# Four banks for token transposes, one weight tile for two narrow projections, and subtractions in four pieces

### What is the reference?

```python
h = rmsnorm(x, g_norm[0])
(fq, fk, fv, ff, cq, ckv, kpe, hq, hf, hi, hg, ga, gb, gc) = jnp.split(h @ w_in, idx, axis=-1)
f_logf = jax.nn.log_sigmoid(ff.astype(jnp.float32) + b_fox.astype(jnp.float32))
q_m = mla_query(cq, pos, g_mla_q, w_mla_uq)
ckv_n = rmsnorm(ckv, g_mla_kv)
kpe_r = rope(kpe, pos)
...
o_fox = fox_prompt(fq, fk, fv, f_logf)
k_m, v_m = mla_keys_values(ckv_n, kpe_r, w_mla_ukv)
o_mla = mla_prompt(q_m, k_m, v_m, pos)
o_hg, hg_state = hgrn_prompt(hq, h_k, hi, h_logf)      # the recurrence
...
merged = (jax.nn.sigmoid(ga) * (o_fox.reshape(B, T, BRANCH_W) @ w_branch[0])
          + jax.nn.sigmoid(gb) * (o_mla.reshape(B, T, BRANCH_W) @ w_branch[1])
          + jax.nn.sigmoid(gc) * (o_hg.reshape(B, T, BRANCH_W) @ w_branch[2]))
x = x + rmsnorm(merged @ w_out, g_norm[1])
```

### What was edited?

The change has three parts. First, the pieces of `tokens` take turns in four banks (T, O, A0, A1) and not in two; the waits for the copies name four pieces accordingly, and the gate product "hi 2" of the recurrence comes behind its token transposes, on TensorE and on VectorE alike. Second, the slot of `ff` takes `kpe`'s 64 columns into its rows 64 to 127, so that one `gemm` gives both; ScalarE keeps the `kpe` rows in a tile of their own, SyncE's queue copies them later into both halves of the tile that the rotation reads, and `kpe`'s own slot and `gemm` are gone. Third, the subtraction of the four slots that GpSimd splits within the recurrence is done in four pieces of 256 columns. The rest of the diff, left out, repeats these waits at other places and adds the new semaphore and tile.

```diff
@@ weight_slots @@
-    w_in(C_FQ, 4, "fq"), w_in(C_FK, 4, "fk"), w_in(C_FF, 1, "ff"), w_in(C_FV, 4, "fv")
+    w_in(C_FQ, 4, "fq"), w_in(C_FK, 4, "fk")
+    s.append(("ff and kpe", 0, KT, C_FF, P - MLA_ROPE, [("ff", 0)]))
+    w_in(C_FV, 4, "fv")
     gates(0), branch(0)
     w_in(C_CQ, QT, "cq"), w_in(C_CKV, MT, "ckv")
-    s.append(("kpe", 0, KT, C_KPE, MLA_ROPE, [("kpe", 0)]))
     gates(1), branch(1)
@@ plan_layer @@
     def tokens(kind):
         for tb in range(TB + 1):
-            tr((kind, "tok", tb))
+            t.add(END_BANKS[tb % 4], (kind, "tok", tb))
...
-    gate("hi"), gate("hi 2")
+    gate("hi")
     tokens("hi")
+    gate("hi 2")
@@ load_slot @@
-            if matrix == "kpe":
-                sp.dma_start(dst[:, :, 0:MLA_ROPE], src).then_inc(raw_arrived[r], 16)
-                sp.dma_start(dst[:, :, MLA_ROPE:P], src).then_inc(raw_arrived[r], 16)
+            if matrix == "ff and kpe":
+                sp.dma_start(dst[:, :, 0:cols], src).then_inc(raw_arrived[r], 16)
+                sp.dma_start(dst[:, :, cols:P], source(l, matrix, row, kt, C_KPE, MLA_ROPE)).then_inc(raw_arrived[r], 16)
@@ sp_layer @@
+                if s == SLOT_OF["ckv", 1]:
+                    emptied(sp, ("br", 0, KT - 1)), emptied(sp, ("br", 0, KT - 2)), emptied(sp, ("ff", 0))
+                    for r in range(2):
+                        load(sp, R["kpe"][MLA_ROPE * r:MLA_ROPE * (r + 1), :], S["kpe_kept"][P - MLA_ROPE:P, :], "kpe")
@@ split_slot(pool, l, s, pieces=1) @@
-            nc.gpsimd.tensor_tensor(low, raw[:, at % RAW, :], high.bitcast(F32), ALU.subtract).then_inc(weights_split, 1)
+            width = KT * P // pieces
+            for c in (slice(j * width, (j + 1) * width) for j in range(pieces)):
+                ins = nc.gpsimd.tensor_tensor(low[:, c], raw[:, at % RAW, c], high[:, c].bitcast(F32), ALU.subtract)
+            ins.then_inc(weights_split, 1)
@@ pool_hgrn @@
-            split_slot(pool, l, SLOT_OF["gate", 2, HG_GATE])
+            split_slot(pool, l, SLOT_OF["gate", 2, HG_GATE], 4)
...
-                    split_slot(pool, l, SLOT_OF["gate", 2, HG_GATE + 1 + i // len(LEVELS)])
+                    split_slot(pool, l, SLOT_OF["gate", 2, HG_GATE + 1 + i // len(LEVELS)], 4)
@@ pe_mla @@
-            gemm(pe, ("kpe", 0), h_hi, h_lo)
             gate_product(pe, "kpe")
             stat(pe, 2)
-            emptied(pe, ("kpe", 0))
+            pe.wait_ge(DMA["kpe"], since(DMA["kpe"], 32))
             rot(pe, 0, kpe)
@@ pe_hgrn @@
-            gate_product(pe, "hi"), gate_product(pe, "hi 2")
+            gate_product(pe, "hi")
             emptied(pe, ("hi", 3)), emptied(pe, ("hi", 2))
             tokens(pe, "hi", [R["hviT"][:, n, :] for n in range(4)])
+            gate_product(pe, "hi 2")
             emptied(pe, ("hi", "tok", TB)), emptied(pe, ("hi", "tok", TB - 1))
+            emptied(pe, ("hi", "tok", TB - 2)), emptied(pe, ("hi", "tok", TB - 3))
@@ act_fox @@
+                new = slice(P - MLA_ROPE, P)
+                copy(both(S["kpe_kept"][new, :]), g_tile(name)[new])
                 nc.scalar.activation(both(S["flogT"][:, :]), g_tile(name, FOX_HEADS), ACT.Identity,
                                      bias=bfox[:, 0:1]).then_inc(empty_sem(name), 1)
@@ act_mla @@
-                evacuate(act, ("kpe", 0), both(R["kpe"][:, :]))
@@ dve_hgrn @@
-                gate(v, "hi"), gate(v, "hi 2")
+                gate(v, "hi")
                 scale(0), scale(1)
                 to_tokens(v, "hi", S["hv"], S["hv_s"], 512)
+                gate(v, "hi 2")
```

More of the change, by code:

```diff
@@ L294, in plan_layer @@
     stat(1)
-    gemm(*[("ckv", n) for n in range(1, MT)], ("kpe", 0))
+    gemm(*[("ckv", n) for n in range(1, MT)])
     gate("kpe")
@@ L450, in hybrid_encoder @@
              ("foS", [P, 4, DEC_SEQ], F32), ("fq_new", [P, FOX_HEADS, DEC_SEQ], F32),
-             ("flogT", [FOX_HEADS, NT], F32), ("flogf", [P, TB + 1, FOX_HEADS], F32), ("clogf", [P, CB, FOX_HEADS], F32)],
+             ("flogT", [FOX_HEADS, NT], F32), ("flogf", [P, TB + 1, FOX_HEADS], F32), ("clogf", [P, CB, FOX_HEADS], F32),
+             ("kpe_kept", [P, NT], F32)],
             [("ckv", [P, MT, NT], F32), ("wukv", [P, MT, 1024], F32),
@@ L515, in hybrid_encoder @@
             "vecs", "columns", "state", "foxc", "wuq", "wukv", "mlac", "mem", "xsc", "clogf",
-            "k_out", "v_out", "ckv_out", "mem_out", "out", "x_out", "x_back")}
+            "kpe", "k_out", "v_out", "ckv_out", "mem_out", "out", "x_out", "x_back")}
         x_arrived = [sem(f"x_arrived_{tb}") for tb in range(TB + 1)]
@@ L544, in hybrid_encoder @@
             (r_lo_ready, 4 + MLP_GROUPS * KT), (DMA["vecs"], VECS), (DMA["columns"], 32), (DMA["state"], 16), (DMA["foxc"], 64),
-            (DMA["wuq"], 32 * QT), (DMA["wukv"], 16), (DMA["mlac"], 48), (DMA["mem"], 16), (DMA["xsc"], 32),
+            (DMA["wuq"], 32 * QT), (DMA["wukv"], 16), (DMA["kpe"], 32), (DMA["mlac"], 48), (DMA["mem"], 16), (DMA["xsc"], 32),
             (DMA["clogf"], 16), (DMA["k_out"], 32), (DMA["v_out"], 64), (DMA["ckv_out"], 64), (DMA["mem_out"], 32),
@@ L668, in source @@
             else:
-                w = A["w_in" if matrix == "kpe" else matrix][l:l + 1]
+                w = A["w_in" if matrix == "ff and kpe" else matrix][l:l + 1]
             w = w.rearrange("a r c -> (a r) c")
@@ L689, in raw_value @@
         def raw_value(at):
-            twice = [N_SLOTS * l + SLOT_OF["kpe", 0] for l in range(DEPTH)]
+            twice = [N_SLOTS * l + SLOT_OF["ff", 0] for l in range(DEPTH)]
             return 16 * (at // RAW + 1) + 16 * sum(k <= at and k % RAW == at % RAW for k in twice)
@@ L736, in split_of, with split_slot @@
             return w_hi[:, BUFFER_OF[at], :], w_lo[:, BUFFER_OF[at], :]
-        def split_slot(pool, l, s):
+        def split_slot(pool, l, s, pieces=1):
             at = N_SLOTS * l + s
@@ L1056, in pe_fox @@
             pe.wait_ge(ncum_ready, since(ncum_ready, 1))
-            emptied(pe, ("fv", "tok", TB))
+            emptied(pe, ("fv", "tok", TB)), emptied(pe, ("fv", "tok", TB - 1))
+            emptied(pe, ("fv", "tok", TB - 2)), emptied(pe, ("fv", "tok", TB - 3))
             def scores(pe, qb, h, dst):
@@ L1639, in act_fox @@
                 emptied(act, ("fk", "tok", TB)), emptied(act, ("fk", "tok", TB - 1))
+                emptied(act, ("fk", "tok", TB - 2)), emptied(act, ("fk", "tok", TB - 3))
                 store(act, "fox_k", l, S["fk_tok"][:, :, :], M["fk_s"][:, :], "k_out")
                 emptied(act, ("fv", "tok", TB)), emptied(act, ("fv", "tok", TB - 1))
+                emptied(act, ("fv", "tok", TB - 2)), emptied(act, ("fv", "tok", TB - 3))
                 store(act, "fox_v", l, S["fv_tok"][:, :, :], S["fv_s"][:, :], "v_out")
@@ L1692, in act_mla @@
                 emptied(act, ("ckv", "tok", TB)), emptied(act, ("ckv", "tok", TB - 1))
+                emptied(act, ("ckv", "tok", TB - 2)), emptied(act, ("ckv", "tok", TB - 3))
                 o = S["mo_tok"]
```

### What did one profiled run look like?

The page is one execution under the profiler, slowest core; times in us unless marked ns, Lnnn a source line. Parts: engine busy times, 40 slices in busy tenths (PEclk is TensorE's granted clock), DMA queues, the critical chain, the costliest instruction groups (busy, mean ns, idle before and its releaser), DMA issues.

```text
span 2623.0 us, 43564 instructions
## 1 busy us (share of the span) xinstructions
PE 2524.6 (96%) x18694; PEld 2364.7 (90%) x18694; DVE 1064.5 (41%) x1691; ACT 723.4 (28%) x1696; POOL 1218.9 (46%) x696
## 2 busy tenths in 40 slices
PE   8999999999999999999999999999989999999998
PEld 7878976998899899999998789779978998999998
DVE  6441123377654441221384412224776345221214
ACT  2052123134523430010131521331354145110112
POOL 4412521465555355565644035216554742655653
PEclk9998999999999999999999999999999999999999
DMA  5401420231142223233334124103302430333222
GB/s 174 135 25 57 121 69 17 77 85 45 50 136 91 73 81 88 86 87 88 89 107 131 41 83 105 43 17 81 93 22 92 137 99 17 105 89 89 87 86 72
DMA packets 354536, 214.62 MB, mean 82 GB/s; under 512 B 22316, under 2 KB 347240, under 8 KB 353704
## 3 DMA queue, kind: packets, MB, share of 16 engines
q1 hardware_dynamic: 320488, 179.73, 23.9%
q10 hardware_dynamic: 33856, 32.10, 3.9%
HBM read 196.09 MB, written 15.71 MB: 81 GB/s over the span
## 4 chain that ended last, share of the span: by engine, by line
PE 84%; DVE 8%; ACT 4%; issue 2%; DMA 1%; POOL 1%; SPq 0%; ACTq 0%; DVEq 0%; POOLq 0%
PE psum L827 20%; PE psum L825 20%; PE psum L826 20%; PE psum L928 2%; PE psum L969 2%; PE psum L837 1%; PE psum L1254 1%; PE psum L1142 1%; PE psum L1065 1%; PE psum L871 1%; PE psum L873 1%; PE psum L872 1%; DVE gate_exp L2242 1%; PE psum L854 1%; PE psum L856 1%
## 5 line engine op out<-in xcount | busy, mean ns | idle before, releaser
L748 POOL CAST w_hi<-w_raw 128x1024 fp32r<-128x1024 f32 x313 | 338.7, 1082 | 1266.8 <-PE psum L827 1088.3
L750 POOL TENSOR_TENSOR w_lo<-w_raw,w_hi 128x1024 fp32r<-128x1024 f32 x313 | 797.0, 2546 | 25.1
L825 PE MATMUL psum<-h_hi,w_hi 128*128 128x272 f32 x2656 | 773.4, 291 | 6.5 <-POOL w_lo L750 3.4
L827 PE MATMUL psum<-h_hi,w_lo 128*128 128x272 f32 x2656 | 771.6, 291 | 0.0
L826 PE MATMUL psum<-h_lo,w_hi 128*128 128x272 f32 x2656 | 766.9, 289 | 0.0
L825 PEld LDWEIGHTS psum<-h_hi,w_hi 128*128 128x128 f32 x2656 | 503.4, 190 | 10.6 <-issue 5.5
L826 PEld LDWEIGHTS psum<-h_lo,w_hi 128*128 128x128 f32 x2656 | 503.7, 190 | 0.7 <-issue 0.5
L827 PEld LDWEIGHTS psum<-h_hi,w_lo 128*128 128x128 f32 x2656 | 502.4, 189 | 0.0
L825 PE MATMUL psum<-r_hi,w_hi 128*128 128x272 f32 x1584 | 458.5, 289 | 4.8 <-DVE hE L2338 3.3
L827 PE MATMUL psum<-r_hi,w_lo 128*128 128x272 f32 x1584 | 460.4, 291 | 0.0
L826 PE MATMUL psum<-r_lo,w_hi 128*128 128x272 f32 x1584 | 456.5, 288 | 0.0
(11 more groups left out here) (404 smaller groups left out, 3932.3 us busy)
## 6 DMA issues: line engine op xcount, KB each, us to landing
w_raw<-in_w_in SPq DMA_DIRECT2D x116, 512.0 KB, 3.8
w_raw<-in_w_up SPq DMA_DIRECT2D x64, 512.0 KB, 4.0
w_raw<-in_w_down SPq DMA_DIRECT2D x64, 512.0 KB, 4.0
w_raw<-in_w_branch SPq DMA_DIRECT2D x24, 512.0 KB, 3.5
w_raw<-in_w_out SPq DMA_DIRECT2D x16, 512.0 KB, 4.0
x_kept<-x SPq DMA_DIRECT2D x2, 2176.0 KB, 11.0
x<-x_kept SPq DMA_DIRECT2D x2, 2176.0 KB, 9.0
fKc<-in_cache_fox_k ACTq DMA_DIRECT2D x4, 1024.0 KB, 7.7
```

Source lines behind the costliest of these rows:

```text
L748: nc.gpsimd.tensor_copy(high, raw[:, at % RAW, :]).then_inc(high_split, 1)
L750: nc.gpsimd.tensor_tensor(low, raw[:, at % RAW, :], high.bitcast(F32), ALU.subtract).then_inc(weights_split, 1)
L825: pe.matmul(dst, whi[:, k, :], hi[:, k, c0:c1], start=k == 0, stop=False)
L827: last = pe.matmul(dst, wlo[:, k, :], hi[:, k, c0:c1], start=False, stop=k == kt - 1)
```

### How long did it take before?

| what | value |
|---|---|
| time, median of 3 runs | 2623.87 us (2619.64 to 2625.54) |
| profiled execution: its own time | 2624.82 us |
| profiled execution: span | 2623.0 us |
| granted TensorE clock, mean, as a share of full speed | 0.985 |
| PE (TensorE matmuls) busy | 2524.6 us, 96% of the span |
| POOL (GpSimd) busy | 1218.9 us, 46% |
| DVE (VectorE) busy | 1064.5 us, 41% |
| ACT (ScalarE) busy | 723.4 us, 28% |
| chain of work that ended last | PE 84%, DVE 8%, ACT 4%, issue 2%, DMA 1%, POOL 1% |

### What did the forecast say?

The prediction took TensorE, busy for 96% of the span, to bound the kernel. Its terms, 12.2 + 8.5 + 1 = 21.7 us less, gave 2602 us, between 2595 and 2609 us.

### Did it help?

Faster: a run takes 0.69% less time than it did.

The kernel after took 2603.68 us (median of 4 runs, 2600.24 to 2606.97) where the kernel before took 2622.80 us (now the median of 4 runs): 19.1 us less, a ratio of 0.9931 with a 95% interval of 0.9920 to 0.9943. Timed a second time beside other kernels it took 2598.80 us where before took 2621.33 us, a ratio of 0.9913 (0.9898 to 0.9927). So the change measured 19 us in one timing and 23 us in the other; what is known of that difference is told further down.

The account below looks back on a forecast made before the run.

Parts of the forecast that it names:

- three terms: Missing kpe product 12.2 us, token transposes' waits 8.5 us, recurrence's subtraction pieces 1 us: 21.7 us less.
- the product that is gone: TensorE, kpe's product: 6.1 us between ScalarE's emptying of ckv's last product and kpe's, 12.2 us in two layers.
- the copy of the kept rows: kpe rows kept by ScalarE: ready long before the rotation, so copying them should cost nothing.
- the fuller product of the forget gate: ff's product on TensorE: its wider use is free, since it was a full 48 matmuls already.
- 8.5 of the 12.0 us of waits: Token transposes and recurrence's first product: of 12.0 us waiting for VectorE's copies, 8.5 us would go.
- VectorE's copies start no earlier: Token transposes: VectorE's copies begin no sooner, so part of the 12.0 us of waits remains.
- the fifth piece to wait: Token transposes: with four banks only the fifth piece still waits for the first copy; no separate size given.
- The term: Recurrence: subtraction pieces may let VectorE's 1.40 us scaling in earlier; 1 us, with 2 us either way.
- The strongest way to the other side: Recurrence: 24 more GpSimd instructions each wait 1.40 us behind a VectorE scaling, costing 34 us, ending at 2636 us.

Follow-up runs that it names:

- transposes alone: Token transposes in four banks and gate product "hi 2" behind the recurrence's tokens, in the kernel before: 2607.73 us, ratio 0.9946.
- joint weights + transposes: The kernel after with the recurrence's subtractions whole again, in one piece: 2597.73 us, ratio 0.9913.
- joint weights alone: The kernel before with only kpe's columns taken into ff's slot, so kpe's own product goes: 2611.49 us, ratio 0.9960.

### Why was the prediction right?

The prediction was 2602 us; the time was 2603.68 us in the first timing and 2598.80 us in the second. It added three terms, and the steps of the traces bear out the order of all three. That the first timing came within 2 us of it is in part luck: two timings of the same kernel lie 4.9 us apart.

**The main cause, by the steps of the traces, is the product that is gone.** TensorE sets the time of this kernel, and the 64 columns of kpe had a product of 48 matmuls of their own in each layer; moved into idle rows of the forget gate's product, they cost none. The prediction read 6.1 us for it from the gap between two reads by ScalarE, 12.2 us in two layers. Measured by TensorE's own starts it is 6.04 and 6.03 us, 12.07 us, in the whole change and with this part alone, which took 10.2 us less than before (6.6 to 14.4 us by its interval). That the copy of the kept rows would cost nothing held: the rotation waits 0.2 us as before, and for another engine. That the fuller product of the forget gate is free held as well: the keys' transposes behind it start at 106.87 us with this part alone, at 106.90 us before, though over all kernels' traces, with the fuller product or without, that start lies between 106.59 and 107.63 us.

**The transposes were a little under-counted.** The prediction took 8.5 of the 12.0 us of waits. The steps shrank by 10.4 us: 4.7 us at the forget branch, 0.9 us at ckv, 4.8 us at the recurrence's tokens. Some 0.7 us of the 4.7 us may be clock: with the transposes alone that step shrank by 4.0 us, at a granted clock of 0.82 in layer 1 where the whole change had 0.91. That VectorE's copies start no earlier held: the first one came 2.04 us after the recurrence's first transpose, 2.03 us before. Two details were off. At the keys it expected the fifth piece to wait; it does not, but the next user of its bank does, by 1.58 us, so that the values' transposes start no earlier behind the keys' than before. VectorE's five copies take 3.07 us there and the transposes 2.35 us, and nothing lies between them and the next user, so the wait only moved on. The values' transposes did gain, 2.3 us: they no longer wait 2.69 us for a first copy that VectorE makes late. And at the recurrence the banks by themselves help little: with the four banks alone the stretch from tokens to first product shrank by 0.45 us a layer, and with the gate product moved behind the tokens as well by 2.4 us, since that product gives VectorE 6 us to finish its copies. The move with two banks only was not run, so what it is worth by itself is not shown.

**The pieces are worth little, as expected.** The term was 1 us, give or take 2; the traces show 0.7 us a layer, and alone the part took 2621.07 us against 2621.64, no difference that the runs can tell. The wait itself is plain in the records: a scaling of VectorE that began within GpSimd's subtraction took 1.40 us instead of 0.72 us and ended 0.67 us after it; with pieces it took 1.14 us. The Trainium skill has a rule for this, on the page "SBUF — State Buffer", section "SBUF: two separate sides": the port pair that VectorE and GpSimd share is "an exclusive lock, not a bandwidth split", held by one instruction to its end. This case's trace agrees: the scaling lost 0.68 us, and with pieces 0.42 us. VectorE lost more than that a little later: the four pieces took 3.82 us where one took 2.83 us, GpSimd's next difference came later, and a VectorE product that now begins 0.10 us into it rose from 0.84 to 1.53 us. TensorE kept its gain all the same: behind the shortened scaling its product starts 1.59 us after the one before it, where it was 1.83 us, and the next one follows 4.36 us later, where it was 4.34 us; three such places make the 0.7 us. The strongest way to the other side, 24 pieces that wait 1.40 us each, did not come: three more pieces cost 1.0 us, not 4.2.

**Where sum and time differ.** The steps that the change touches shrank by 23.9 us in the trace (12.1 + 10.4 + 1.4); the times say 19.1 and 22.5 us. What lies between goes with TensorE's granted clock. In stretches that the change does not touch, the same 252 matmuls took 39.2 us at a clock of 1.00 in one trace and 45.2 us at 0.85 in another. Over the 86 runs whose clock is on record, a run is shorter within its own kernel and timing by 1.7 us for every 0.001 of mean clock (correlation -0.79). With the means of these runs, and the difference taken at the clock of the kernel before by that slope:

```
kernel                       runs   mean us   mean clock   difference   at before's clock (estimate)
before                         36   2621.95     0.9849
whole change                    9   2601.02     0.9859        -20.9        -19.2
joint weights + transposes      6   2599.79     0.9868        -22.2        -18.8
joint weights alone             8   2611.62     0.9852        -10.3         -9.7
transposes alone                5   2607.84     0.9876        -14.1         -9.4
four banks alone               11   2616.77     0.9865         -5.2         -2.3
pieces alone                   11   2620.98     0.9852         -1.0         -0.5
```

By this estimate the parts add up to 19.6 us and the whole to 19.2 us, and the excess of the transposes alone goes with the clock. This is a correlation; the clock was not varied by itself. Nor is it shown that the clock is chance: the 31 runs of kernels with four banks had a mean clock of 0.9866, the 55 with two banks 0.9850, so the shorter waits may themselves raise it, and the correction would then take away a part of what the transposes are worth. The times alone do not settle which of the two parts is larger (10.2 us for the joint weights, 13.9 us for the transposes). That the steps of the traces sum to 5 us more than the corrected means is left open; the nine runs of the whole change have a standard deviation of 4.1 us.

### What carries over to other kernels?

On an engine that is busy throughout, look for products whose output rows are mostly empty: columns from another projection of the same input ride along free, and the saving is the whole length of a product, here 6.0 us each. When a producer waits for banks, more banks let it pass a late first copy, as at the values here (2.3 us), but where the next user of a bank follows at once the wait moves on to that user, as at the keys; independent work placed behind the burst, as the gate product here, covers it. To time parts that are worth a few us in a kernel that varies by ten, compare the lengths of steps in the traces and note the granted clock beside each: at kpe and at ckv the steps repeated to 0.05 us from trace to trace, while a step in which the clock fell moved by up to 1.0 us with none of TensorE's work in it changed, and the attention by up to 6 us.

### What did the runs show of the hardware?

The granted clock fell in the first branch, at its small transposes with waits between them and in its attention, and not to the same extent in every run: the same 252 matmuls of the first branch's cached part took 39.2 us at a clock of 1.00 in one trace and 45.2 us at 0.85 in another. Removing the waits from such a stretch did not by itself bring the full clock: the values' transposes of layer 1 ran without a wait among them and still at the lower level. The windows view of the kernel after at the keys' and the values' transposes of layer 1 (stretch, length, busy time of PE, PEld, DVE, ACT, POOL, granted clock, DMA share, GB/s):

```profile
107.00:113.00 6.00, 4.19 (x35) 3.63 (x33) 3.86 (x10) 0.61 (x1) 3.38 (x2) 1.00 0.33 91
113.00:118.00 5.00, 4.73 (x25) 4.00 (x26) 4.80 (x9) 0.00 (x0) 0.00 (x0) 0.66 0.95 305
```

At a clock of 1.00 the keys' 20 transposes took 2.35 us, and the values' 20, of the same shape, 4.23 us at 0.66, a mean of the two levels 1.2 and 2.4 GHz; in the kernel before, 12 of these took 2.93 us, so they were slow there too. In the kernel after, TensorE had stood 1.58 us and 0.34 us for copies before the fall. The Trainium skill, page "TensorE: Matmul & The Clock Gate", Part 1, calls the two levels idle or cold and busy or warm, and says that the number of cold matmuls varies from run to run of the same kernel. The runs agree that the clock varies, with means of 0.982 to 0.988 and times of 2616.38 to 2628.09 us in 25 runs of the kernel before.

An instruction of 32 elements a partition on VectorE (hkd) took 1.01 us in the recurrence, before and after alike; in the kernel after it ran from 610.48 to 611.49 us and so ended with GpSimd's cast of a whole slot (609.95 + 1.50 us), and before from 623.33 to 624.34 us (cast 622.81 + 1.50 us). The change leaves that cast in one piece; why the two end together was not tested.
